# The scaling of the second gate's weights moves from VectorE to ScalarE, with the order of steps laid out anew

**Profile.** How to read it: one execution, slowest core, us unless ns; L and a number is a source line. 1 busy time by engine, 2 the same in 40 slices (tenths; PEclk the granted TensorE clock), 3 DMA queues, 4 the chain that set the end, 5 groups by cost and what they waited for, 6 DMA issues and landing times.

```text
span 994.0 us, 20335 instructions; the slowest of 8 cores (990.4 to 994.0 us)
## 1 busy us (share of the span) xinstructions
PE 948.3 (95%) x4592; PEld 440.2 (44%) x4684; DVE 814.0 (82%) x1172; ACT 708.6 (71%) x1203; POOL 511.5 (51%) x773
## 2 busy tenths in 40 slices
PE   6999898989999999999999999999999999999996
PEld 3444343434444444444444444444444444444442
DVE  3588788878789888988888978988879988887856
ACT  5687768776577767877777777767777776777643
POOL 4356666654365563524554755565555455334542
PEclk9999999999999999999999999999999999999998
DMA  9979999966569657666766748667565664655344
GB/s 229 210 149 167 204 221 202 253 189 165 155 171 261 165 160 205 186 171 173 198 173 153 216 146 218 162 179 189 150 196 163 168 152 135 157 169 162 124 128 135
DMA packets 144887, 176.66 MB, mean 178 GB/s; under 512 B 79361, under 2 KB 83969, under 8 KB 144770
## 3 DMA queue, kind: packets, MB, share of 16 engines
q1 hardware_dynamic: 136706, 160.67, 58.0%
q0 software_dynamic: 8064, 14.68, 10.5%
HBM read 143.50 MB, written 29.12 MB: 174 GB/s over the span
## 4 chain that ended last, share of the span: by engine, by line
PE 69%; DVE 10%; issue 8%; ACT 7%; DMA 3%; POOL 1%; SPq 1%; DVEq 0%; ACTq 0%; POOLq 0%
PE psum L649 43%; PE psum L704 10%; PE psum L714 10%; PE psum L724 3%; DVE wk L950 2%; DMA wr<-w_in 1%; ACT wk L809 1%; DMA xs<-xp 1%; DVE ub L925 1%; ACT L809 1%; DVE wk L1033 1%; PE psum L679 1%; PE psum L691 1%; ACT L817 1%; PE psum L681 1%
## 5 line engine op out<-in xcount | busy, mean ns | idle before, releaser
L649 PE MATMUL psum<-ut,wr 128*128 128x512 bf16 x2755 | 633.8, 380 | 16.4 <-DMA wr<-w_in 4.4
L649 PEld LDWEIGHTS psum<-ut,wr 128*128 128x128 bf16 x2816 | 272.7, 98 | 340.2 <-issue 23.1
L950 DVE SCALAR_TENSOR_TENSOR wk<-psum,cvec,wk 128x511 f32<-128x511 f32 (+2 forms) x192 | 143.6, 748 | 21.3 <-ACT convh L770 2.2
L714 PE MATMUL psum<-wpg,u2t 128*128 128x512 bf16 x519 | 118.5, 379 | 0.5
L704 PE MATMUL psum<-wout,mg 128*128 128x512 bf16 x498 | 114.7, 379 | 4.5 <-POOL mg L1224 3.6
L1241 POOL TENSOR_TENSOR xrt<-xrt 128x1024 f32<-128x1024 f32 x29 | 65.1, 2245 | 97.9 <-DVE xrt L1062 97.9
L1190 POOL TENSOR_TENSOR mg<-wk 128x512 bf16<-128x512 f32 x64 | 94.8, 1481 | 10.9 <-PE psum L704 10.7
L1224 POOL TENSOR_TENSOR mg<-mg,wk 128x512 bf16<-128x512 bf16 x64 | 76.9, 1201 | 43.6 <-DVE wk L1040 42.7
L842 ACT ACTIVATE wk<-psum 128x512 f32<-128x512 f32 x64 | 38.1, 595 | 69.6 <-PE psum L649 58.1
L764 ACT ACTIVATE wk<-psum,cvec 128x512 f32<-128x512 f32 x64 | 49.8, 778 | 45.2 <-PE psum L649 25.0
L714 PEld LDWEIGHTS psum<-wpg,u2t 128*128 128x128 bf16 x528 | 51.5, 98 | 61.3
(11 more groups left out here) (160 smaller groups left out, 1484.5 us busy)
## 6 DMA issues: line engine op xcount, KB each, us to landing
wr<-win_bf SPq DMA_DIRECT2D x264, 256.0 KB, 3.4
xrt<-xp SPq DMA_DIRECT2D x32, 512.0 KB, 4.6
xs<-xp SPq DMA_DIRECT2D x30, 512.0 KB, 5.4
yp<-xrt SPq DMA_DIRECT2D x28, 512.0 KB, 3.3
wr<-w_in POOLq DMA_DIRECT2D x44, 256.0 KB, 8.4
win_bf<-wr SPq DMA_DIRECT2D x44, 256.0 KB, 7.6
xrt<-w_ple_gate SPq DMA_DIRECT2D x8, 512.0 KB, 8.2
p<-pp SPq DMA_DIRECT2D x32, 128.0 KB, 4.2
```

What stands on the lines that cost most here:

```text
L649: mm = pe.matmul(b[:, 0:N], lhsT=wv[:, kc, :], rhs=ut_v[:, kc, :], start=(kc == 0), stop=(kc == 7))
L714: mm = pe.matmul(b, lhsT=u2t_v[:, kc, :], rhs=wpg_v[:, kc, hf * 512:(hf + 1) * 512], start=(kc == 0), stop=(kc == 7))
L950: dve.scalar_tensor_tensor(out=acc[:, j:N], in0=bank("xl", it)[:, 0:N - j], scalar=w, in1=acc[:, j:N], op0=ALU.mult, op1=ALU.add).then_inc ...
```

**Starting point.**

| what | value |
|---|---|
| time, median of 3 runs | 996.19 us (995.94 to 996.75) |
| time of the profiled execution | 995.65 us |
| its span on the slowest core | 994.0 us (cores 990.4 to 994.0) |
| TensorE busy (matmul) | 948.3 us, 95% |
| VectorE busy | 814.0 us, 82% |
| ScalarE busy | 708.6 us, 71% |
| GpSimd busy | 511.5 us, 51% |

**Reference program.**

```python
u = rmsnorm(x, norm_mix)
xl, gl, xp, gp, ml, mp = split(u @ w_in)
xc, new_conv = causal_conv(xl, conv_s, conv_w, conv_b)
h, new_lru = rg_lru(xc, ...)                 # scan over time
lru_out = h * silu(gl)
pooled, new_pool = multi_pool(xp, pool_s, pos0)
pool_out = (einsum(pooled, w_pool) + b_pool) * pool_scale * silu(gp)
merged = sigmoid(ml) * lru_out + sigmoid(mp) * pool_out
x = x + merged @ w_out
gate = sigmoid(rmsnorm(x, norm_ple) @ w_ple_gate)   # norm_ple goes into w_ple_gate's rows
x = x + gate * (p @ w_ple)
y = rmsnorm(x, final_norm)
```

**Patch.** The scaling of w_ple_gate's rows leaves VectorE's program and becomes a copy with a per-row scale on ScalarE, at the same places; half of norm_ple is worked out once, in eight new columns of a small constants tile. The tables of places differ in many single entries; below are most of them, in short, and the warm-up matmuls (WARM: extra matmuls ahead of a step).

```diff
-HBA, HBI, CL, HCL, BPS = 0, 8, 16, 24, 32
+HBA, HBI, CL, HCL, BPS, HG2 = 0, 8, 16, 24, 32, 40
 ODD:        gates 1.0469 -> 1.0709, scan 2.4459 -> 2.4019, xp 0.8226 -> 0.7852, asq -3.5054 -> -3.0356, a2 1.3767 -> 1.4729
 EVEN_FIRST: copy 0.0729 -> 0.0892
 ODD_FIRST:  save 1.508 -> 1.472, conv 0.2148 -> 0.3008, sqrt 1.586 -> 1.5443, gp 0.2045 -> 0.1451
 OUT:        gate 2.53 -> 2.5493, ysq 2.9622 -> 2.9387, store 3.8106 -> 3.7781
 C_PLACE:    tiles 10 to 13 by under 0.07 slots, 29 a little denser, 30 and 31 about 0.51 slots earlier
 A_PLACE, X_PLACE, W_PLACE: single entries (the second weight mark -0.9897 -> -1.303)
-WARM = dict(atr=[0, 0, 8, 11, 3, 3, 2, 2], xl=[3, 6], gates=[0, 0, 0, 0, 0, 0, 4, 0, ...], ..., o=[0, ..., 0])
+WARM = dict(atr=[0, 0, 8, 12, 3, 3, 2, 2], xl=[4, 6], gates=[3, 0, 0, 0, 0, 0, 4, 0, ..., 1, 0, 0], ..., o=[0, ..., 1])
     for u in range(8):
-        at(6.2 + u, "dve", "wpg", u)
+        at(6.2 + u, "act", "wpg", u)
         at(4.2 + u, "sp", "wpgload", u)
...
+            elif step == "wpg":                      # ScalarE's program
+                u = it
+                act.wait_ge(s["inv"], 1)
+                act.wait_ge(s_pg[u % 2], 16 * (u // 2 + 1))
+                act.activation(out=wpg_v[:, u, :], in_=UST[u % 2], func=AF.Copy,
+                               scale=CV2[:, HG2 + u:HG2 + u + 1]).then_inc(s["wpg"], 1)
...
+                dve.tensor_scalar(out=CV2[:, HG2:HG2 + 8], in0=CV[:, G2:G2 + 8], scalar1=0.5, scalar2=None,
+                                  op0=ALU.mult)
...
-            elif step == "wpg":                      # VectorE's program
-                u = it
-                dve.wait_ge(s_pg[u % 2], 16 * (u // 2 + 1))
-                dve.tensor_scalar(out=wpg_v[:, u, :], in0=UST[u % 2], scalar1=CV[:, G2 + u:G2 + u + 1], scalar2=0.5,
-                                  op0=ALU.mult, op1=ALU.mult).then_inc(s["wpg"], 1)
```

More of the change, by code:

```diff
@@ L33 @@
 ODD = dict(halo=-0.1214, xl=-0.0066, copy=0.0356, save=1.1518, gl=0.0033, conv=0.2148, ml=0.2853, tgl=0.1463,
[L34 to L39, removed]
+           tml=0.3345, sml=0.6459, gates=1.0709, tri=1.1435, exp=1.3756, ti=1.3871, sqrt=1.6583, scan=2.4019,
+           out=2.9391, xphalo=0.5758, xp=0.7852, xpcopy=0.9192, win=1.2352, pl=1.4276, gp=0.0674, mp=0.8491,
+           tgp=0.8161, pg=1.0488, tmp=0.8496, smp=1.0074, spg=1.0572, add=1.3506, atr=-0.0235, asq=-3.0356,
+           asc=-0.8538, a2=1.4729, xcb=0.2748)
+EVEN_FIRST = dict(halo=-0.5618, xl=0.0018, copy=0.0892, save=0.1737, gl=-0.0639, conv=0.0665, ml=0.2076,
                   tgl=0.2685, tml=0.4572, sml=0.6005, gates=1.2052, tri=1.2655, exp=2.321, ti=1.7721, sqrt=2.6735,
@@ L43 @@
                   atr=1.1192, asq=-3.6563, asc=0.3171, a2=2.3535, xcb=0.424)
[L44 to L48, removed]
+ODD_FIRST = dict(halo=-0.2436, xl=0.0674, copy=0.2415, save=1.472, gl=0.0998, conv=0.3008, ml=0.1911, tgl=0.1658,
+                 tml=0.2851, sml=0.7939, gates=1.0654, tri=1.2667, exp=1.3411, ti=1.4098, sqrt=1.5443,
+                 scan=2.2619, out=2.7063, xphalo=0.9016, xp=0.7232, xpcopy=0.8331, win=1.2352, pl=1.6402,
+                 gp=0.1451, mp=0.8184, tgp=0.7931, pg=0.2006, tmp=0.8496, smp=0.9729, spg=1.0432, add=1.1251,
+                 atr=-0.0003, asq=-3.2427, asc=-1.2278, a2=1.3422, xcb=0.6036)
 OUT = dict(pb=0.6792, o=0.5879, cadd=0.6414, cast=0.8853, csq=1.065, cpow=1.7403, t=1.1566, pgm=2.3824, th=2.4169,
-           f=2.3834, gate=2.53, res=2.5499, ysq=2.9622, ypow=3.1639, fin=3.5446, store=3.8106)
+           f=2.3834, gate=2.5493, res=2.5499, ysq=2.9387, ypow=3.1639, fin=3.5446, store=3.7781)
 L_STEPS = (("halo", "pool"), ("xl", "pe"), ("copy", "act"), ("save", "pool"), ("gl", "pe"), ("conv", "dve"),
@@ L116 @@
            (5, 22.0925, 0.935), (6, 23.1498, 0.744), (7, 25.7425, 0.745), (8, 26.0884, 1.07), (9, 28.7674, 1.105),
[5 rows of a table removed]
-LAST = len(C_PLACE) - 1
[L124 to L135, removed]
[5 rows of a table added]
+LAST = len(C_PLACE) - 1
+A_PLACE = [(-0.92, -1.1, -1), (-0.7253, -0.95, -0.8738), (-0.62, -0.8616, -0.69), (-0.5, -0.6791, -0.53), (0.2827,
+           -0.0023, 0), (0.42, 0, 0.2), (0.62, -0.0672, 0.4023), (0.82, 0.3576, 0.5797), (11.9232, 10.8, 11.9401),
+           (13.3175, 11.4298, 12.4623), (13.9688, 12.5572, 13.8385), (15.1116, 13.4705, 14.1232)]
+WARM = dict(atr=[0, 0, 8, 12, 3, 3, 2, 2], xl=[4, 6], gates=[3, 0, 0, 0, 0, 0, 4, 0, 0, 0, 0, 0, 0, 1, 0, 0],
+            pg=[0, 0, 0, 0, 1, 0, 0, 0, 0, 0, 0, 0, 0, 1, 0, 0], o=[0, 0, 0, 0, 0, 0, 0, 0, 1])
+X_PLACE = [(-1.0023,), (-0.737,), (-0.7347,), (-0.5325,)]
+W_PLACE = [(-1.3776,), (-1.303,), (-0.858,), (-0.4938,)]
 def host(S, c, per=2):
@@ L355, in build_program @@
     CV = sb("cvec", [128, 96])
-    CV2 = sb("cvec2", [128, 40])
+    CV2 = sb("cvec2", [128, 48])
     INVC = sb("invc", [128, 4 * 16])
```

**Forecast.** TensorE was taken to bound most of the kernel, with VectorE behind early waits. Half of the 6 us taken off VectorE, 3 us, was to reach the end, other places a few tenths either way: 993.3 us, range 989.5 to 997.5.

**After the run.** Run time went up by 1.0%.

| | before | after |
|---|---|---|
| time, median | 996.18 us (995.94 to 996.75) | 1007.13 us (1005.36 to 1008.36) |
| ratio, 95% interval | | 1.0105 (1.0092 to 1.0118): slower |
| span of the slowest core in the profile | 994.0 us | 1006.1 us |
| mean granted TensorE clock, by core | 0.995 to 0.997 | 0.987 to 0.994 |
| first matmul with the gate's weights, mean of the cores | 233.6 us | 244.1 us |

The last two rows place the loss. It is complete before the first tile of the second stage reaches the gate, some 235 us into a kernel of 1000; from there on both kernels run alike, in spite of all the new places.

What follows compares the result with a forecast made beforehand.

Steps and rivals of the forecast that it cites:

- The new places elsewhere: Outside the early gate-weight preparation, shifted single steps meet an already full TensorE: a few tenths of a us either way.
- 6 us leave the engine behind 9.8 us of waits: Early, between 90 and 230 us: eight scalings leave VectorE, which ends 9.8 us of TensorE's waits; 3 us gained.
- Eight copies on ScalarE of about 1.2 us each: While the second gate's weights are prepared, ScalarE gains 9.6 us of copies, without paying the 1.28 us table load again.
- The strongest way to the other side: Early, ScalarE becomes the limit: 5 of its 9.6 us reach the chain against 1 us won; slower had chance 0.19.

**Why the prediction was wrong.**

The prediction was 993.3 us, in a range from 989.5 to 997.5, and the kernel took 1007.13 us, 1.05% more than before. Two parts of the change cost, each of them about half a per cent by itself; with both undone, the rest of it costs nothing that can be measured.

**The main cause** is that in the stage where the first two blocks run interleaved, two parts of the change make steps late that TensorE waits for. First, a new place (0.2148 to 0.3008 slots) puts the previous chunk's scan ahead of the next chunk's convolution on VectorE: with this entry alone changed in the old kernel it took 1.0054 times as long (1.0033 to 1.0075), and TensorE's wait for the input of the recurrent gates, which comes from that convolution, went from 3.6 to 14.2 us on one core. Second, the eight copies stand in ScalarE's order ahead of steps that others wait for, four ahead of the convolution's first step and four ahead of the gates' activation: with the move alone the old kernel took 1.0057 times as long (1.0035 to 1.0080). There the wait for the gates' input stayed as it was (3.6 and 3.8 us on one core), while TensorE's wait for the PSUM banks that the convolution reads went from 2.4 to 4.7 us and its waits behind ScalarE from 1.4 to 4.1 us. With both undone and every other new place kept it took 1.0002 times as long (0.9992 to 1.0012). How the loss divides between the two isn't sharp: on one core they cost 8.68 and 5.56 us alone and 10.16 us together, and undoing the convolution's place alone left a loss of 0.71%, undoing the move alone one of 0.70% by the medians.

Point by point:

- *"The new places elsewhere shift single steps against a TensorE that is already full, worth a few tenths either way."* This step failed: one of those places cost 0.54% by itself, some 5 us. It holds after 235 us, where both kernels need 748.3 us from the first to the last matmul with the gate's weights. It fails in the interleaved stage, where the prediction itself had read 3.81 and 4.41 us of 25 lost by TensorE. The diff showed the entry; that its small step passes the place of another step, the scan of two slots back, had to be worked out from two entries: the scan stands at 2.2619 of a slot two earlier, 0.2619 of this one, between 0.2148 and 0.3008.
- *"6 us leave the engine behind 9.8 us of waits, and I expect half of it, 3 us, to reach the end."* This term had the wrong sign: the move alone cost 0.57%, some 5.7 us. That VectorE ends TensorE's waits doesn't say that VectorE's own work makes it late. With the move alone VectorE's busy time between 95 and 200 us fell by 10 us on one core (90.98 to 80.93), and its largest waits for ScalarE rose from 7.1 to 17.4 us.
- *Eight copies on ScalarE of about 1.2 us each, and no table load for them.* Right: the copies take 1.165 us in the median, and no load stands before them. The Trainium skill, in "ScalarE: Activation LUTs" (section "Table sets: the hidden batching unit"), says that copy is part of every function set; the trace agrees, with 98 table loads on each core in both kernels and none before a copy. A short copy ahead of steps that others wait for is nevertheless in the way: with the move alone, 0.7 us of each 1.16 us came out at the end of the stage on one core.
- *The strongest way to the other side, ScalarE becoming the limit, about 1000 us.* Right in kind and near in size for the half that it describes: 1.0057 times 996.18 is 1001.9 us. It was given too small a chance, because ScalarE's busy share was compared with the window and not its place in the order of steps.
- *What no part of the prediction had:* the clock. With the scan ahead of the convolution TensorE waits for the gates' input three or four times on a core, 2.2 to 3.3 us each. Behind most of these waits the granted clock fell to 1.2 GHz, mostly for 3.4 us (28 falls on the eight cores in the first 260 us, one before), which brought the next gates 1.69 us later on one core; later waits took back a part of that. With extra matmuls in those waits the clock stayed at 2.4 GHz there and the loss was 0.78% for 1.05%.

**What to carry to other kernels.**

Work taken off the engine that ends the waits helps only if that engine is late from its own work; look at what it waits for, and where in the other engine's order the moved work will stand. Where a table of places sets the order, a change of a few hundredths of a slot is nothing or an exchange of neighbours, so list the exchanges in the stage that has idle time before pricing the rest. A wait of TensorE of some 3 us can bring a slower clock behind it, so its length alone is not its whole price.

**What the runs showed of the hardware.**

A VectorE addition of three columns took, at its longest, nearly as long as the three steps of the convolution (2.41 us for 2.45). All 48 of them in the changed kernel, slowest core (shortest, median, longest in ns):

```profile
L946 DVE TENSOR_TENSOR wk<-wk,hc x48: 130/154/2407, 44.8 to 925.8; 128x3 f32<-128x3 f32 x48
```

Its median is 154 ns and its longest 2407 ns. On core 0 it took 2.39 and 2.40 us right behind the scan, and each time it ended within 0.02 us of a GpSimd multiplication (67.55 and 67.53 us the first time). The scan before it took 1.93 us for 1.28 in the old order, and GpSimd's addition of that moment 1.99 us for 1.18. In "SBUF — State Buffer", section "Who interferes with whom", the Trainium skill says that a VectorE instruction with two inputs in SBUF and a GpSimd instruction that reads SBUF contend, and that the later one waits for the other's end. The ends in this trace fit such a wait, but only in part: the multiplication began at 66.28 us, after the VectorE addition (65.16 us), so the addition was not the later of the two. No run here took GpSimd's work away, so the share of this in the 2.98 us by which the gates' input came late is not shown.

On core 0 TensorE's clock fell behind a single idle time of 3.23 us, and it stayed at 1.2 GHz for some 3.4 us although TensorE was working again. The length of the wait doesn't decide it alone: on core 2 the same wait of 3.24 us, up to 71.04 us, brought no fall (granted clock 1.00 between 66 and 78 us), and on core 0 a wait of 2.15 us near 166 us brought one.
